# Nine more places for gathered rows in the buffers of the latent steps

## The edit

Nine stretches of the latent steps' work buffer, 1024 floats each, become places for rows in steps 1 and 3. Seven are permitted from row 16 of the previous step's v rows on: five of them up to the end of the point `("mid", 0)`, two up to the end of `("wq", 3)`. Two more are permitted from the end of the point `"wo"` to the end of `("choose", 0, 7)`. The gather queue waits once a step for the last transposition of the scan's result (`yT`) and once for the last head's output (`o`). Within the two steps the number of permitted places is then 17 from row v16, 19 in the point `("mid", 0)`, 14 up to the end of `("wq", 3)`, 12 up to the end of `("choose", 0, 7)` and 10 behind it, where it was 10 throughout.

```diff
--- before.py
+++ after.py
@@ -161,7 +161,7 @@
             sems["psum_full", n] = stack.enter_context(nc.semaphore(f"psum_full{n}"))
             sems["psum_taken", n] = stack.enter_context(nc.semaphore(f"psum_taken{n}"))
         w_landed = [stack.enter_context(nc.semaphore(f"w_landed{n}")) for n in range(W_PLACES)]
-        row_landed = [stack.enter_context(nc.semaphore(f"row_landed{n}")) for n in range(RING + W_SLOTS * DB * CHUNK // D + 33)]
+        row_landed = [stack.enter_context(nc.semaphore(f"row_landed{n}")) for n in range(RING + W_SLOTS * DB * CHUNK // D + 42)]
         u_used = stack.enter_context(nc.semaphore("u_used"))
         v_used = stack.enter_context(nc.semaphore("v_used"))
         M = Marks(sems, events)
@@ -409,13 +409,14 @@
 
 
         plans = gather_plans(steps)
-        stream, after_step = [], {}
+        stream, after_step, stands = [], {}, {}
         for k, plan in enumerate(plans):
             for name, events in plan.items():
                 if name is None:
                     after_step[k] = len(stream)
                 stream += [(kind, ek, t, r) for kind, ek, t, i in events if kind in "uv"
                            for r in range(i * UNIT, (i + 1) * UNIT)]
+                stands[k, name] = len(stream)
         first_v = next(key for key in stream if key[0] == "v")
         row_no = {key: n for n, key in enumerate(stream)}
         slots = [held[:, :] for held in rows]
@@ -432,6 +433,21 @@
         spare([wring[i][:, j * D:(j + 1) * D] for i in range(W_SLOTS) for j in range(DB * CHUNK // D)],
               row_no["u", STEPS - 1, 0, 0], len(stream))
         spare([region(i * D, D) for i in range(16)], after_step[STEPS - 1], len(stream))
+        scanned = [region(at, D) for at in (3072, 4096, 5120, 6144, 7168)]
+        scanned_end = [region(at, D) for at in (15128, 16152)]
+        attended = [region(at, D) for at in (8216, 9240)]
+        for k in (1, 3):
+
+            behind_scan, behind_heads = row_no["v", k - 1, 0, 4 * UNIT], stands[k, "wo"]
+            if k == 1:
+                places = len(slots)
+                spare(scanned, behind_scan, stands[k, ("mid", 0)])
+                spare(scanned_end, behind_scan, stands[k, ("wq", 3)])
+                spare(attended, behind_heads, stands[k, ("choose", 0, 7)])
+            else:
+                extra.append((range(places, places + 5), behind_scan, stands[k, ("mid", 0)]))
+                extra.append((range(places + 5, places + 7), behind_scan, stands[k, ("wq", 3)]))
+                extra.append((range(places + 7, places + 9), behind_heads, stands[k, ("choose", 0, 7)]))
         slot_of, held_before, filled, last_in = [], {}, {}, {}
         for n in range(len(stream)):
             free = list(range(RING)) + [i for which, first, last in extra if first <= n < last for i in which]
@@ -444,6 +460,8 @@
         left_by = {after_step[STEPS - 3]: ("picked", STEPS - 3, 1),
                    after_step[STEPS - 2]: ("picked", STEPS - 2, 0),
                    after_step[STEPS - 1]: ("picked", STEPS - 1, 1)}
+        scanned_by = {row_no["v", k - 1, 0, 4 * UNIT]: k for k in (1, 3)}
+        attended_by = {stands[k, "wo"]: k for k in (1, 3)}
         counts = {"u": 0, "v": 0}
         used_after = {}
         for key in stream:
@@ -650,6 +668,12 @@
                     pool.wait_ge(*after("picked", k, t))
                 if n in left_by:
                     pool.wait_ge(*after(*left_by[n]))
+                if n in scanned_by:
+
+                    pool.wait_ge(*full("yT", scanned_by[n], 1))
+                if n in attended_by:
+
+                    pool.wait_ge(*full("o", attended_by[n], 1, ATT_HEADS - 1))
                 if held_before[n] is not None:
                     before = stream[held_before[n]]
                     pool.wait_ge(u_used if before[0] == "u" else v_used, used_after[before])
```

## The computation

```python
def peer_ffn(h, lp):                      # DEPTH = 2, D_MODEL = 1024
    q = (xt @ lp["peer_wq"]).reshape(n_tok, PEER_HEADS, 2, PEER_HALF)
    s = jnp.einsum("thmd,mhnd->thmn", q, lp["peer_keys"])
    ...                                   # top 16 of both halves, top 16 of their sums
    idx = jnp.take_along_axis(cand_i, pos, axis=-1)
    g = jax.nn.softmax(top_s, axis=-1)
    def block(args):                      # 128 tokens
        xb, ib, gb = args
        act = jnp.einsum("td,thkd->thk", xb, u_tab[ib])
        return jnp.einsum("thk,thkd->td", jax.nn.gelu(act) * gb, v_tab[ib])

def trunk_layer(x, cond, ...):
    mix = token_mixers(modulate(x, norm1_w, sh1, sc1), ...)   # pool | scan | attention, then w_out
    x = x + g1 * mix
    x = x + g2 * peer_ffn(modulate(x, norm2_w, sh2, sc2), lp)
```

## Baseline

| | |
|---|---|
| median of 3 runs | 2935.16 us (2924.44 to 2939.68) |
| the profiled execution, its time | 2924.94 us |
| its span | 2923.1 us |
| busy: TensorE, VectorE, GpSimd, ScalarE | 53%, 53%, 50%, 8% |
| gathers (queue q0) | 805.40 MB, 72.2% of the DMA engines' span |
| weights and the rest (queue q1) | 175.02 MB, 15.0% |
| mean rate of all DMA | 336 GB/s |

### One profiled run, no edit

How to read it: one execution, slowest core, us unless ns; L and a number is a source line. 1 busy time by engine, 2 the same in 40 slices (tenths; PEclk the granted TensorE clock), 3 DMA queues, 4 the chain that set the end, 5 groups by cost and what they waited for, 6 DMA issues and landing times.

```text
span 2923.1 us, 20662 instructions
## 1 busy us (share of the span) xinstructions
PE 1549.9 (53%) x6664; PEld 666.8 (23%) x6664; DVE 1558.8 (53%) x4154; ACT 245.8 (8%) x555; POOL 1464.9 (50%) x1540
## 2 busy tenths in 40 slices
PE   4768745766333655564346784577530154452466
PEld 1435432353001221142001253245100010000011
DVE  0227785555886345356830568372769554444600
ACT  1211021100000011000000012200100000000000
POOL 0000534444664655455666524542665666666664
PEclk7879777878665876777567896887755566665667
DMA  6554998887999999999999878886896999999997
GB/s 266 211 227 152 405 352 295 325 329 273 344 367 408 414 413 379 383 372 411 356 352 409 312 312 315 295 333 243 306 355 257 380 364 368 373 375 377 371 363 291
DMA packets 241466, 981.74 MB, mean 336 GB/s; under 512 B 26744, under 2 KB 29176, under 8 KB 231376
## 3 DMA queue, kind: packets, MB, share of 16 engines
q0 software_dynamic: 221184, 805.40, 72.2%
q1 hardware_dynamic: 20176, 175.02, 15.0%
HBM read 977.08 MB, written 3.24 MB: 335 GB/s over the span
## 4 chain that ended last, share of the span: by engine, by line
issue 26%; PE 21%; DVE 21%; DMA 12%; POOL 11%; another core or an unknown queue 7%; ACT 2%; SPq 0%; DVEq 0%; ACTq 0%; POOLq 0%
PE psum L914 6%; PE acc L954 5%; POOL work L657 4%; DMA rows<-peer_u_in,idx 4%; POOL rows L657 4%; DVE rows L1641 4%; DMA rows<-peer_v_in,vidx 3%; PE psum L903 2%; DVE work L1641 2%; DVE work L1251 2%; POOL wring L657 2%; DVE work L1248 1%; DMA work<-peer_v_in,vidx 1%; PE psum L718 1%
## 5 line engine op out<-in xcount | busy, mean ns | idle before, releaser
L657 POOL DMA_INDIRECT rows<-peer_u_in,idx x496 | 470.3, 948 | 676.8 <-DVE idx L1336 287.7
L1641 DVE CUSTOM_DVE_ANT_0 rows<-rows,h_kept 128x1024 f32<-128x1024 f32 x496 | 584.0, 1218 | 173.1 <-DMA rows<-peer_u_in,idx 132.2
L657 POOL DMA_INDIRECT rows<-peer_v_in,vidx x454 | 438.4, 966 | 394.3 <-PE acc L954 197.2
L954 PE MATMUL acc<-rows,vw 128*32 128x512 f32 x1664 | 371.1, 834 | 380.1 <-DMA rows<-peer_v_in,vidx 216.6
L954 PE MATMUL acc<-work,vw 128*32 128x512 f32 x736 | 218.7, 843 | 335.4 <-remote 129.0
L1641 DVE CUSTOM_DVE_ANT_0 work<-work,h_kept 128x1024 f32<-128x1024 f32 x208 | 247.6, 1219 | 157.9 <-DMA work<-peer_u_in,idx 112.6
L657 POOL DMA_INDIRECT work<-peer_v_in,vidx x242 | 230.2, 951 | 182.2 <-issue 65.8
L657 POOL DMA_INDIRECT work<-peer_u_in,idx x208 | 196.5, 945 | 117.8 <-issue 56.1
L914 PE MATMUL psum<-work,wring 128*128 128x256 f32 (+1 forms) x960 | 189.1, 356 | 61.0 <-issue 58.8
L954 PEld LDWEIGHTS acc<-rows,vw 128*32 128x32 f32 x1664 | 73.8, 135 | 608.7 <-issue 583.2
L718 PE MATMUL psum<-wring,work 128*128 128x512 f32 (+1 forms) x464 | 184.8, 553 | 28.1 <-DMA wring<-w_in_in 20.0
(11 more groups left out here) (215 smaller groups left out, 1737.7 us busy)
## 6 DMA issues: line engine op xcount, KB each, us to landing
wring<-mod_w_in SPq DMA_DIRECT2D x21, 2048.0 KB
wring<-w_in_in SPq DMA_DIRECT2D x18, 2048.0 KB
wring<-peer_wq_in SPq DMA_DIRECT2D x15, 2048.0 KB
wring<-w_out_in SPq DMA_DIRECT2D x7, 2048.0 KB
rows<-peer_u_in,idx POOLq DMA_INDIRECT x496
rows<-peer_v_in,vidx POOLq DMA_INDIRECT x454
work<-mod_w_in SPq DMA_DIRECT2D x3, 2048.0 KB, 7.2
wring<-w_in_in SPq DMA_DIRECT2D x4, 1056.0 KB
```

The costliest lines, as they stand in the source:

```text
L657: nc.gpsimd.indirect_dma_start(slots[slot_of[n]], None, table, bass.IndirectOffsetOnAxis(ap=at[:, col + r:col + r + 1], axis=0))\
L954: ins = mm(acc[half][QUAD * j:QUAD * (j + 1), :], w[:, at:at + QUAD], four[j][0][:, half * CHUNK:(half + 1) * CHUNK], start=(r == 0), stop ...
L1641: V.tensor_tensor_reduce(held, held, h_kept[:, :], 1.0, 0.0, ALU.mult, ALU.add, dots[:, dots_at(k, t) + r:dots_at(k, t) + r + 1]).then_inc ...
```

## On the chip

New time over old: 1.0061, so slower.

The change made the kernel slower: 2952.56 us median of 10 runs (2945.26 to 2956.96) against 2933.48 us (2924.44 to 2941.56), a ratio of 1.0061 with a 95% interval of 1.0045 to 1.0078. The time lies 15.6 us above the range that was given. In a second comparison the same kernel took 2940.69 us against 2933.13 us, 1.0030 (1.0011 to 1.0049). So the size of the loss is 8 to 19 us by the medians; its sign is the same in both.

What follows compares the result with a forecast made beforehand. The prediction took the gathers to set the kernel's end. Rows held ahead (2.7 to 5.4 us) and earlier projections (about 4 to 6 us) made some 8 us a step, 16 us for two: 2919 us, range 2900 to 2937.

Steps and rivals of the forecast that it cites:

- Seven rows move into the idle heads: Attention heads of each latent step: the gather queue, allowed 17 rows ahead, fetches seven rows at DMA shares 0.64 and 0.72.
- A microsecond comes off only where an idle DMA is filled: Whole kernel: gathers, 1,536 rows at 1.35 us each, set the end; the DMA idles in heads and behind query projections.
- Two to four more rows are held when the hole begins, 2.7 to 5.4 us: Behind the query projections: 14 then 12 places instead of 10 hold more rows, gaining 2.7 to 5.4 us a step.
- The projections get free 4 to 6 us sooner: Query projections: three to five fewer rows to fetch between heads' end and hole, freeing them about 4 to 6 us sooner.
- The heads' own row waits are an unsure extra: Attention heads: TensorE's waits for rows, put at 13.6 us in the second latent step, might shrink; an unsure extra gain.
- The strongest way to a slower time: the fuller DMA starves TensorE in the heads: Heads and projections: TensorE and weight loads starved, dense chain slips 10 us a step, about 2950 us; slower by over 0.5%: 0.11.
- The queue's new waits: Gather queue: its new wait for the scan's end costs a microsecond or two, set against the gains.

## Looking back

### Why the prediction was wrong

The prediction was 2919 us, from 16 us less; the kernel took 2952.56 us, 19 us more than before, and 7.6 us more in a second comparison of the two. The main cause of the measured loss, as far as the profiles show it, is in the attention heads: with seven more places for rows, the heads of each latent step last 88.1 us instead of 81.1 us (means of eight and six profiled steps, without overlap), and the stages behind them give back less than that. The heads are taken from ScalarE's copy of the scan's result to its last copy of a head's output; behind them come the query projections and the two choices of the experts, one for each tile. The dense chain is this work, in its order; the hole is the wait of the gather queue for TensorE behind the projections.

**"Seven rows move into the idle heads", at no cost: this is the step that failed.** The prediction's sum has no term for what the seven rows cost there. It took the heads to be idle from two stretches of 25 us with DMA shares of 0.64 and 0.72. The first of them, 1800 to 1825 us, lies ahead of the heads, which begin at 1831 us. Over the whole heads the DMA was busy for 0.87 and 0.83 of the time before the change (from:to, length, engines, PEclk, DMA share, GB/s; first and second latent step):

```profile
469.83:544.42 74.59, 45.97 (x278) 18.85 (x280) 30.36 (x93) 17.64 (x54) 41.71 (x44) 0.87 0.87 316
1831.12:1913.19 82.07, 46.32 (x278) 19.93 (x280) 30.23 (x93) 17.63 (x53) 41.63 (x44) 0.85 0.83 298
```

and after it:

```profile
470.99:559.23 88.24, 47.33 (x278) 20.24 (x280) 30.32 (x93) 17.61 (x53) 47.45 (x51) 0.79 0.83 309
1856.39:1945.23 88.84, 47.58 (x278) 20.22 (x280) 30.46 (x93) 17.67 (x53) 47.59 (x51) 0.79 0.83 307
```

In both steps 50 rows were issued in the heads instead of 43, but the share did not rise (in all profiles its mean is 0.84 with the seven places and 0.82 without). The rows came at about the same rate, in longer bursts, and the heads grew by 7.0 us. Of TensorE's waits for rows, 13.6 us, that the prediction put into the heads, 8.6 us lie ahead of them too. With the seven places alone, without the two that follow the heads, the kernel was 12.5 us slower than before.

**"A microsecond comes off only where an idle DMA is filled": the gathers do not set the end of the latent steps.** The first row behind the choice of the experts is released by the last result of that choice, before and after the change. GpSimd, which issues in a fixed order, waits for it for 4.2 us before the change and 5.9 us after it in the first latent step, and for 15.9 us in the second in both kernels; the profiles of the seven other runs have the wait too. What sets the steps' length there is the dense chain.

**"Two to four more rows are held when the hole begins, 2.7 to 5.4 us": two, and worth less than the heads lost.** The places are taken back on the way, and rows are used at fixed points of the dense work. GpSimd, having run ahead, stood still for 14.2 us at the first point behind the heads where it had stood for 8.3 us. Two more rows had been issued when the hole behind the projections began, and the hole itself stayed (44.4 us in the second latent step, 43.0 before). The second choice of the experts, behind it, was 1.5 us shorter in the first latent step and 3.9 us in the second.

**"The projections get free 4 to 6 us sooner": right way, half the size.** TensorE is held while gathers fill the DMA, and with fewer rows left to fetch the projections took 87.8 us instead of 90.1, 2.3 us a step. That the hold is real was shown by letting at most three gathers be on the way: the same projections then took 59.2 us, with the DMA at 311 to 345 GB/s instead of 410, though the kernel as a whole was 0.95% slower than before, as its rows came late for the choice of the experts.

**"The heads' own row waits are an unsure extra": they went, and the heads got longer all the same.** TensorE's waits for rows in the first latent step's heads fell from 4.1 us to none in the trace.

**"The strongest way to a slower time: the fuller DMA starves TensorE in the heads": this is close to what happened.** It was put at 10 us a step in the dense chain, and slower by over 0.5% was given a chance of 0.11. The weight loads had no part in it that can be seen. ScalarE's waits that the profile gives no releaser for, in the lines looked at waits for results of TensorE, were 9 to 17 us in heads with ten places and 20 to 32 us in heads with seventeen. Letting at most three gathers be on the way brought them to 0.0 in both steps. The same mechanism stood in the sum as a gain (fewer rows beside the projections) and only as a rival where it was a loss (more rows beside the heads), though a row fetched earlier is a row fetched beside something. What the heads lose, 7 us, is given back by 2.3 us in the projections and 1.5 to 3.9 us in the second choice; over the whole stretch from the heads to the end of the choices 3.5 us remain in the first latent step and 2.1 us in the second.

**The queue's new waits, "a microsecond or two":** nothing that can be seen. The kernel with the two waits and no new place took 2932.82 us against 2933.13 us.

**What stays open.** The stages add up to a loss of 5.6 us, and the medians to one of 8 to 19; the stages are from single executions, which differ among themselves by 10 us in the heads even where the kernels are the same there. So the longer heads are shown, and that they are the whole loss is not. That the stalls alone make the loss is argued, not shown: with at most three gathers on the way in the heads alone they were gone, but TensorE then waited 15.4 us for rows instead in the first latent step, the heads were still 83 to 85 us long, and the kernel was 0.46% slower than before. The rival account, by which the taking back of places makes the loss, had put that run at 15 us or more above the kernel before, and one with the limit up to the choices at 20 us or more; they took 15 and 24 us. Against it stands that the dense work took no longer where five places are taken back, right behind the heads (40.6 us in the mean, 40.8 without). No run kept the places to the end of the step, so it is not ruled out. What exactly holds the engines is open too: the limit slows the DMA and GpSimd's issuing together, and no run parts the two. The records speak for late instructions and not for slow ones. VectorE's timeline of the changed kernel in the first choice, where no instruction waits for another engine:

```profile
725.48 0.21 DVE L1275 FIND_INDEX8 work<-work 128x8 uint32<-128x54 f32 x1
725.60 0.07 DVE L1275 MATCH_VALUE_LOAD work<-work 128x8 f32 x1
726.86 0.22 DVE L1275 FIND_INDEX8 work<-work 128x8 uint32<-128x54 f32 x1 [1.17 <-issue]
726.99 0.07 DVE L1275 MATCH_VALUE_LOAD work<-work 128x8 f32 x1
728.28 0.22 DVE L1275 FIND_INDEX8 work<-work 128x8 uint32<-128x54 f32 x1 [1.21 <-issue]
734.00 0.09 DVE L1280 MATCH_VALUE_LOAD work<-work 128x8 f32 x1 [5.49 <-remote]
734.07 0.20 DVE L1280 MATCH_REPLACE8 work<-work 128x54 f32<-128x54 f32 x1
```

Instructions of 0.2 us follow each other by 0.12 us, then by 1.46 and 1.42 us, and then there is none for 5.5 us. Each still takes its usual 0.07 to 0.22 us, and a dot product of 128x1024 takes 1218 ns in the mean, as before. The Trainium skill (SBUF — State Buffer, Who interferes with whom) says that DMA never contends with a compute engine. The durations agree with it; whether the late starts go against it is open, as it is not known what holds them. The Trainium skill (Runtime: NRT & Kernel Launch, Instruction fetch mechanics) says that the instructions come in blocks of 16 KiB through a DMA queue of the sequencer's own, at a cost that is mostly hidden. The trace has such queues, 54 packets and 0.88 MB on q8 and 52 packets and 0.43 MB on q14. A wait for a late block would have to end with one, and in two of the waits no block comes: from 476 to 488 us, in the wait of 12.0 us that ScalarE has in the heads, and from 726.5 to 734 us, in VectorE's of 5.5 us, the DMA engines moved gathers alone. The queues of the first of these windows, in full:

```profile
q0 software_dynamic: 1354, 4.92, 102.5%
```

### What to carry to other kernels

More buffers for a prefetch pay only if the lead can be kept to a point where the transfers set the time, and if the stage that the transfers move into has room for them: read its share of the DMA over the whole stage, here 0.83 and 0.87, and not from one or two slices. If a result of the dense chain releases the next transfers, and the buffers are taken back before it, most of the lead is handed back and its side effects stay. Look, in the trace, for the row whose release ends the stage, and ask what released it. And before work is moved beside another stage, read what that stage does today under a full DMA: here 17 matmuls in 25 us at 410 GB/s, against 107 at 311 GB/s.

### What the runs showed of the hardware

- Beside gathers that run back to back (one indirect DMA of 0.5 MB every 1.24 us, 410 GB/s) ScalarE and VectorE started instructions late, by 1.2 to 12 us in the lines shown of the heads and the first choice. TensorE's results came late with it: ScalarE stood idle for 10.5 and 29.9 us before two results of the projections, and for 3.07 us each when the gathers had paused. With at most three such transfers on the way (311 to 345 GB/s in the projections, 277 and 281 GB/s in the heads) ScalarE's unnamed waits in the heads were 0.0 us and the projections took 59.2 us instead of 87.5 to 91.0.
- The granted clock of TensorE was 0.63 in the 25 us shown beside full gathers, between its levels of 1.2 and 2.4 GHz and nearer the lower one, while TensorE was busy for 6.69 us of them. In the two stretches shown with the limit on gathers, TensorE busy throughout, it was 0.92 and then 1.00, the level of 2.4 GHz.
- Profiled executions differ by 10 us in one stage of 80 us that is the same in both programs (74.6 and 84.7 us), and the loss of one and the same change was 0.61% and 0.30% in two comparisons whose intervals just overlap (1.0045 to 1.0078 and 1.0011 to 1.0049). A difference of 20 us between two single traces was read as the place of the loss, and runs of the parts didn't bear it out.
